# Summing each 128 partitions of a modulation row by a product with a column of ones instead of transposing and reducing it

**Profiler page.** One profiled execution on the slowest core, in us unless ns is written; L12 is line 12 of the kernel. 1 busy time (PEld: TensorE's weight loads), 2 busy tenths in 40 slices (PEclk: granted clock), 3 DMA queues, 4 the chain that ended last, 5 costly groups with the idle time before them and its releaser, 6 DMA issues.

```text
span 2620.5 us, 39880 instructions
## 1 busy us (share of the span) xinstructions
PE 2349.3 (90%) x17006; PEld 1677.7 (64%) x17006; DVE 962.3 (37%) x1735; ACT 511.2 (20%) x1072; POOL 147.4 (6%) x142
## 2 busy tenths in 40 slices
PE   8999899999999899999999899998777777877876
PEld 6858678888858778887788788754333333333333
DVE  3767635321743622241479932411111111111112
ACT  3116320001116311101136521211000000000002
POOL 0410010000320010000000100000000000000000
PEclk9999999999999999999999999988787878788788
DMA  8346347556332255364200034689999999999998
GB/s 342 132 184 262 129 183 279 220 218 257 129 131 110 113 201 219 129 270 159 81 1 4 3 151 172 258 358 427 428 428 429 428 428 429 429 428 428 428 428 349
DMA packets 48785, 667.09 MB, mean 255 GB/s; under 512 B 5530, under 2 KB 5573, under 8 KB 7568
## 3 DMA queue, kind: packets, MB, share of 16 engines
q1 hardware_dynamic: 46928, 657.81, 61.3%
q0 software_dynamic: 1728, 7.38, 0.8%
HBM read 664.11 MB, written 1.05 MB: 254 GB/s over the span
## 4 chain that ended last, share of the span: by engine, by line
PE 64%; DMA 25%; DVE 8%; ACT 2%; issue 1%; POOL 0%; DVEq 0%; SPq 0%; POOLq 0%
PE bank L2769 30%; PE bank L2745 18%; DMA arena<-exp_w 16%; DMA ring<-exp_w 9%; PE bank L2753 7%; PE bank L3041 2%; PE bank L2989 2%; DVE arena L2462 2%; PE bank L2757 1%; PE bank L2004 1%; DVE hT L2621 1%; PE bank L2786 1%; ACT arena L2388 0%; PE bank L3009 0%; PE bank L2762 0%
## 5 line engine op out<-in xcount | busy, mean ns | idle before, releaser
L2769 PE MATMUL bank<-hT,ring 128*128 128x256 f32 x2880 | 638.6, 381 | 1.0 <-DMA ring<-w_mlp_up 1.0
L2769 PEld LDWEIGHTS bank<-hT,ring 128*128 128x128 f32 x2880 | 546.6, 191 | 96.9 <-issue 21.1
L2753 PE MATMUL bank<-ring,arena 128*32 128x256 f32 (+1 forms) x2944 | 311.9, 574 | 118.9 <-DMA ring<-exp_w 105.4
L2753 PEld LDWEIGHTS bank<-ring,arena 128*32 128x32 f32 x2944 | 106.7, 129 | 294.7 <-issue 189.5
L2753 PE MATMUL bank<-arena 128*32 128x512 f32 (+1 forms) x1072 | 159.4, 728 | 78.3 <-DMA arena<-exp_w 77.4
L2769 PE MATMUL bank<-arena,ring 128*128 128x256 f32 x1024 | 222.9, 379 | 1.5 <-DVE arena L2703 1.5
L1631 DVE COPY arena<-bank 128x512 f32<-128x512 f32 x64 | 44.3, 692 | 460.9 <-PE bank L2753 460.9
L2769 PEld LDWEIGHTS bank<-arena,ring 128*128 128x128 f32 x1024 | 193.8, 190 | 27.8 <-DVE arena L2703 1.9
L2745 PE MATMUL bank<-arena 64*128 64x128 f32 (+4 forms) x1156 | 206.8, 376 | 3.9 <-ACT arena L2371 1.6
L2745 PEld LDWEIGHTS bank<-vec,arena 128*128 128x128 f32 x1160 | 157.8, 219 | 62.0 <-issue 61.8
L2745 PEld LDWEIGHTS bank<-arena 64*128 64x128 f32 (+1 forms) x1156 | 136.6, 194 | 62.2 <-issue 47.1
(11 more groups left out here) (345 smaller groups left out, 2214.4 us busy)
## 6 DMA issues: line engine op xcount, KB each, us to landing
ring<-exp_w SPq DMA_DIRECT2D x124, 2048.0 KB, 25.9
arena<-exp_w SPq DMA_DIRECT2D x65, 2048.0 KB, 26.4
ring<-w_in SPq DMA_DIRECT2D x38, 2048.0 KB, 8.0
ring<-ada_w SPq DMA_DIRECT2D x24, 2048.0 KB, 7.7
ring<-w_mlp_up SPq DMA_DIRECT2D x16, 2048.0 KB, 7.5
ring<-w_mlp_down SPq DMA_DIRECT2D x16, 2048.0 KB, 8.0
ring<-mod_w SPq DMA_DIRECT2D x12, 2048.0 KB, 7.5
ring<-w_out SPq DMA_DIRECT2D x6, 2048.0 KB, 7.5
```

The costliest lines, as they stand in the source:

```text
L2753: mm = nc.tensor.matmul(o, a, b, start=(start and i < 4), stop=(stop and i >= len(pairs) - 4))
L2769: mm = nc.tensor.matmul(b[:, i * SEQ:(i + 1) * SEQ], w[:, k, j * P:(j + 1) * P], rhs(k), start=(k == 0), stop=(k == count - 1))
```

**Old kernel.**

- median of 3 runs: 2622.26 us
- lowest and highest: 2617.08 and 2622.29 us
- the profiled execution: 2622.26 us
- its span, first to last instruction: 2620.5 us
- TensorE busy with matmuls: 2349.3 us (90%)
- TensorE weight loads (they overlap matmuls): 1677.7 us (64%)
- VectorE busy: 962.3 us (37%)
- ScalarE busy: 511.2 us (20%)
- mean granted TensorE clock: 0.930

**Computes.**

```python
    cond = jax.nn.silu(c)
    for l in range(DEPTH):
        mod = (cond @ ada_w[l] + ada_b[l])[:, None, :]
        shift_m, scale_m, gate_m, shift_f, scale_f, gate_f = jnp.split(mod, 6, axis=-1)
        h = rms_norm(x, norm_mix_g[l]) * (1.0 + scale_m) + shift_m
        ...
        x = x + gate_m * y
        h = rms_norm(x, norm_mlp_g[l]) * (1.0 + scale_f) + shift_f
        x = x + gate_f * (jnp.square(jax.nn.relu(h @ w_mlp_up[l])) @ w_mlp_down[l])
```

**Modification.** Each block of 128 columns of the summed tile, still the stationary operand, is multiplied by one column of ones where it was multiplied by the identity. The product is one column of 128 sums, so a job writes 128x4 values into its bank where it wrote 128x512. VectorE adds the bias to these four columns straight from the bank; its reduction over the bank, the four columns in `stat` and the wait for its own last instruction are gone.

```diff
@@ -2475,10 +2475,7 @@
                 for key in now:
                     to, bias = mod_target(*key, 1)
                     b = filled(dve, key)
-                    columns_of = stat[:, 52:56]
-                    chain(v.tensor_reduce(columns_of, b[:, :].rearrange("p (a b) -> p a b", b=P), AX.X, ALU.add))
-                    free(v.tensor_tensor(to, columns_of.unsqueeze(2), bias, ALU.add), key)
-                    emptied(dve, key)
+                    free(v.tensor_tensor(to, b[:, 0:4].rearrange("p (a b) -> p a b", b=1), bias, ALU.add), key)
 
             def context(what, n):
                 if what == "cT":
@@ -2817,7 +2814,7 @@
                     b = start(key)
                     pe.wait_ge(mod_summed, summed[0])
                     for j in range(4):
-                        mm = turn(b[:, j * P:(j + 1) * P], row_of(key)[:, j * P:(j + 1) * P])
+                        mm = product(b[:, j:j + 1], [(row_of(key)[:, j * P:(j + 1) * P], col("ones"))])
                     finish(mm)
 
             def mlp_columns(l, what, i):
```

**Predicted.** TensorE was taken to pace the MLPs (15 of 23 chunks), VectorE only the first layer's attention. From 2622 us, products counted as nothing and reductions saving 2 us gave 2620 us, range 2614.5 to 2624.5 us.

**Effect.** The edit cost 0.57% of the run time.

The changed kernel takes 2636.7 us (median of 6 runs, 2630.4 to 2638.9), the kernel before 2622.3 us in the same session (6 runs, 2617.1 to 2624.8). The ratio is 1.0057 with an interval of 1.0043 to 1.0072: slower by 15 us, 11 to 19 us by the interval (14 us between the two medians). The forecast was 2620 us, no change.

A forecast was written before the change was run, and what follows sets the result against it.

The forecast's parts named there:

- the price of a product on TensorE: On TensorE, four transposes a chunk become one-column products, 110 against 109 ns each; 92 x 1 ns, 0.1 us, counted as nothing.
- 23 reductions of 688 ns: On VectorE, removing them frees 15.8 us of busy time, mostly idle time regained by an engine that waits anyway.
- the three on the chain: Three reductions in the first layer's attention, about 0.7 us each with the hand-over to the add; 1.8 to 2.1 us saved.
- The way to the other side: On TensorE, four small products among wide matmuls run slower than transposes: 10 us, 2 us back, 2630 us; slower 0.06.

**Why the prediction was wrong.**

**The step that failed is the price of a product on TensorE.** The prediction compared four transposes in 0.44 us with "32 one-column products" in 3.49 us, found 110 and 109 ns, and counted the exchange as nothing. The 32 were records of the profile, and the kernel leaves two of them for each float32 product. It had 16 products there, 218 ns each, twice a transpose, which leaves one record. The code could have told: the group at 1100 us is the job `fsum` of the long convolution, which sums four column blocks of 128 over four tiles of rows, one product each, so 16 products. The records after the change show it, eight in 0.81 us for four in 0.44 us. With what the wide matmuls behind them lose, a chunk costs TensorE 0.46 us more, and 23 chunks cost 10.6 us, where the sum had 0.

**Main cause of the outcome.** It is this time on TensorE, which has no slack in the MLPs. With the products alone and VectorE's reduction kept the kernel took 2637.8 us, as slow as the whole change at 2636.7; with the reduction alone taken away it took 2623.2 us, where the kernel before took 2622.1 in the same session. With the same products on bfloat16 operands, which leave one record of 28 ns (four in 0.11 us) for two of 101 ns, it took 2614.0 us, 9 us faster than before. And without any product, doubling the transposes, so eight records of 109 ns a chunk, cost 12 us.

**What one record stands for.** The Trainium skill says in "FP8 and Floating Point Precision", TensorE Precision Notes, that a true FP32 product takes four passes through the array. The trace shows two matmul records and two weight loads a product, so its records can't be taken for passes; they can't be taken for instructions of the program either. The Trainium skill's "TensorE: Matmul & The Clock Gate", LDWEIGHTS, gives columns / 1.2 ns for a weight load, an estimate of 107 ns for 128 columns. The float32 records are near it, 101 ns from one to the next with one moving column; the bfloat16 ones, 28 ns, aren't, and the same page's Fast Weight Load, which it says is not used for FP32, would be a reason. That a float32 record is paced by its weight load fits both, but no run here varied the load alone.

**The reductions.** That 23 reductions of 688 ns are mostly VectorE's idle time was right: 15.5 us of busy time went and the kernel did not gain. The 2 us forecast for the three on the chain were there at first. Without the reductions TensorE was 1.45 us ahead at 282 us, but at 298 us only 0.1 us, because a stretch at the lower clock (0.50) began about 2 us later and took in a group of 20 records, 5.18 us for 3.46, for which VectorE then waited. Measured, this part was worth 0 us, with 3 us possible.

**The way to the other side.** The prediction named it: four products slower by 110 ns each, 92 x 0.11 = 10 us, for 2630 us. TensorE's part was sized well, 10 us for the 10.6 of the traces; the time was 7 us short, 2 of them for reductions that gave nothing back. It was given 6 in 100 because the rows seemed to exclude it, and they did so only by the wrong count. The range went up to 2624.5 us and so held only the case of equal prices.

**What stays open.** TensorE's extra 10.6 us are a little under the measured cost of the change, 11 to 19 us by its interval. With the products alone it was 16 us for 10.6, with them twice 34 for 31, with transposes doubled 12 for 10, with them four times 29 for 30. So there may be some 3 to 5 us more in the kernels with float32 products; whether it grows with their number the intervals don't tell. The clock at the lower level varies by more between single executions (the shares missing from a granted clock of 1.00 add up to 14 to 26 us up to 1740 us in the traces of eight kernels), and the runs don't separate the two.

**What to carry to other kernels.**

Before a price is read from a group of the profile, divide its count of records by the number of instructions in the code: a float32 product left two records and cost 202 to 218 ns even with a single moving column, a float32 transpose left one and cost about 110. Exchanging transpose and reduction for a product with ones gives VectorE 0.7 us a piece and charges TensorE 0.46 us for four blocks; that pays only where VectorE sets the pace, and here TensorE did. Where bfloat16 is exact enough for the sum, the same exchange gave 9 us instead of costing 15.

**What was unexpected of the hardware.**

One-column products of a 128x128 block took 28 ns each in bfloat16, read with a stride of two elements from float32 words, against 202 ns in float32, a factor of seven where two was expected. And wide matmuls behind one-column products took 13.89 to 13.90 us for 64, in both types, where behind transposes they took 13.81 us, some 0.08 us a group, which the 28 ns products paid as well.
